# Decayed keys turned by VectorE and moved by transfers in a hybrid RG-LRU and HGRN2 block

**Profile.** The page is one execution under the profiler, slowest core; times in us unless marked ns, Lnnn a source line. Parts: engine busy times, 40 slices in busy tenths (PEclk is TensorE's granted clock), DMA queues, the critical chain, the costliest instruction groups (busy, mean ns, idle before and its releaser), DMA issues.

```text
span 411.2 us, 4704 instructions; the slowest of 8 cores (409.5 to 411.2 us)
## 1 busy us (share of the span) xinstructions
PE 401.8 (98%) x1918; PEld 334.3 (81%) x1918; DVE 235.1 (57%) x254; ACT 250.9 (61%) x243; POOL 57.1 (14%) x99
## 2 busy tenths in 40 slices
PE   8999999999999999999999999999999999999994
PEld 7887878888888888888888888888887888889783
DVE  3796887497696338456254242551443439388742
ACT  4893757776996287794275752960975317247521
POOL 1011781020111001000501201201100100000000
PEclk9999999999999999999999999999999999999998
DMA  7963929659359576545897999499695509727201
GB/s 206 328 238 103 210 46 226 140 95 311 99 84 214 163 153 146 125 88 104 217 180 209 226 194 264 108 208 241 144 210 155 104 3 303 212 98 215 93 0 51
DMA packets 11541, 66.94 MB, mean 163 GB/s; under 512 B 1664, under 2 KB 2176, under 8 KB 5376
## 3 DMA queue, kind: packets, MB, share of 16 engines
q0 software_dynamic: 7488, 50.33, 53.0%
q1 hardware_dynamic: 3888, 16.30, 13.1%
q10 hardware_dynamic: 144, 0.00, 0.0%
HBM read 66.11 MB, written 0.52 MB: 162 GB/s over the span
## 4 chain that ended last, share of the span: by engine, by line
PE 87%; DMA 7%; ACT 4%; issue 1%; DVE 0%; SPq 0%; DVEq 0%; ACTq 0%
PE prod L1361 29%; PE prod L1373 21%; PE mix L1422 11%; PE mix L1373 8%; PE prod L1313 5%; PE prod L1548 4%; DMA lo<-pairs 3%; PE mix L1313 2%; DMA WO<-w_out 2%; DMA R<-xT 1%; PE mix L1460 1%; ACT lo L583 1%; PE mix L1447 1%; PE mix L1438 1%; ACT WOh L832 1%
## 5 line engine op out<-in xcount | busy, mean ns | idle before, releaser
L1361 PE MATMUL prod<-xh,hi 128*128 128x512 f32 x208 | 81.6, 392 | 0.0
L1361 PE MATMUL prod<-xh,lo 128*128 128x512 f32 x208 | 81.0, 390 | 0.0
L1361 PE MATMUL prod<-xl,hi 128*128 128x512 f32 x208 | 81.0, 389 | 0.0
L583 ACT ACTIVATE lo<-hi 128x2048 fp32r<-128x2048 f32 x22 | 41.5, 1904 | 18.9 <-DMA hi<-pairs 18.9
L1373 PE MATMUL prod<-hi,xh 128*128 128x512 f32 x128 | 50.5, 394 | 0.4 <-DMA lo<-pairs 0.4
L1373 PE MATMUL prod<-lo,xh 128*128 128x512 f32 x128 | 49.9, 390 | 0.0
L1373 PE MATMUL prod<-hi,xl 128*128 128x512 f32 x128 | 49.8, 389 | 0.0
L1361 PEld LDWEIGHTS prod<-xh,hi 128*128 128x128 f32 x208 | 39.1, 188 | 8.4 <-DVE TH L913 0.4
L1361 PEld LDWEIGHTS prod<-xh,lo 128*128 128x128 f32 x208 | 39.0, 188 | 8.2
L1361 PEld LDWEIGHTS prod<-xl,hi 128*128 128x128 f32 x208 | 39.1, 188 | 7.8
L568 ACT ACT_TABLE_LOAD x27 | 34.6, 1283 | 1.7 <-PEq L1639 1.2
(11 more groups left out here) (235 smaller groups left out, 739.1 us busy)
## 6 DMA issues: line engine op xcount, KB each, us to landing
hi<-pairs POOLq DMA_DIRECT2D x22, 1024.0 KB, 6.5
lo<-pairs POOLq DMA_DIRECT2D x22, 1024.0 KB, 9.7
WO<-w_out SPq DMA_DIRECT2D x4, 2048.0 KB, 10.5
gwh<-gates POOLq DMA_DIRECT2D x4, 512.0 KB, 6.7
gwl<-gates POOLq DMA_DIRECT2D x4, 512.0 KB, 5.1
XC<-xT SPq DMA_DIRECT2D x3, 512.0 KB, 14.2
R<-xT SPq DMA_DIRECT2D x4, 256.0 KB, 6.1
I<-xT SPq DMA_DIRECT2D x2, 512.0 KB, 8.9
```

The lines of the kernel that those rows point to most:

```text
L583: A(lo[i][:], hi[i][:], ACT.Copy, scale=-1.0).then_inc(minus_high, 1)
L1361: ins = M(product(g)[:, half * HALF:(half + 1) * HALF], w[:, i % 2, k], u[:, half, k], start=(first and k == 0), stop=(last and k == KD - 1))
```

**Starting point.**

| what | value |
|---|---|
| time, median of 3 | 414.06 us (413.73 to 414.58) |
| profiled execution, its own time | 412.88 us |
| its span on the slowest core | 411.2 us |
| TensorE busy | 401.8 us, 98% |
| VectorE busy | 235.1 us, 57% |
| ScalarE busy | 250.9 us, 61% |
| DMA engines busy, 200 to 280 us | 0.87 |
| ScalarE copy of the turned keys, one | 0.92 us |

**Reference program.**

```python
u = rmsnorm(h, pre_norm_w)                      # 1024 x 1024
p = u @ w_in                                    # 1024 x 6144
lru_x, lru_gate, q, f_raw, v, hgrn_gate = split(p)
f = lb + (1 - lb) * sigmoid(f_raw)              # forget gate, 8 heads of 128
k = 1 - f; g = log(f)
# per head, over the tokens in chunks:
state = exp(b_last) * state + sum_s (k * exp(b_last - b))[s, :] v[s, :]   # b = cumsum(g)
o = (silu(q) * exp(b)) @ state + masked scores @ v
y = concat(rg_lru(conv(lru_x)) * silu(lru_gate), rmsnorm(o) * silu(hgrn_gate))
out = h + rmsnorm(y @ w_out)
```

**Modification.** VectorE turns each 32x32 block of the decayed keys in place of TensorE's transposes, writing into SB; SyncE then issues 16 transfers for each head, each of 32 partitions by 224 elements, which put the blocks into the right partition group. `state` reads the keys of token block c from the moved tile with a stride of seven elements. ScalarE's copies are gone. The fourth keys tile is LF and not SB. The scan of the next head waits for the moves of the last. The tiles V 4 and V 5 take the second half of their contraction first.

```diff
-        KE = [KEt[0][:], KEt[1][:], GT1[:, 0:HIST], SB[:, 0:HIST]]
+        KE = [KEt[0][:], KEt[1][:], GT1[:, 0:HIST], LF[:]]
+        def keys_chunk(h, c):
+            return keys_tile(h).rearrange("p (k c) -> p c k", c=NHT)[:, c]
+        def moved(h):
+            return keys_moved, 16 * (P // TURN) ** 2 * (h + 1)
@@ SyncE
+                def move_keys(h):
+                    sp.wait_ge(keys_turned, h + 1)
+                    if 2 <= h < 6:
+                        sp.wait_ge(state_done, h - 1)
+                    elif h == 6:
+                        sp.wait_ge(gate_transposed, 2)
+                    n = HIST // (P // TURN)
+                    for i in range(P // TURN):
+                        for q in range(P // TURN):
+                            sp.dma_start(keys_tile(h)[TURN * q:TURN * (q + 1), n * i:n * (i + 1)],
+                                         SB[TURN * i:TURN * (i + 1), n * q:n * (q + 1)]).then_inc(keys_moved, 16)
+                for h in range(NH):
+                    move_keys(h)
@@ ScalarE
-                        act.wait_ge(keys_transposed, h)
+                        act.wait_ge(keys_turned, h)
-                    A(keys_tile(h), mix[0][:, 0:HIST], ACT.Copy).then_inc(keys_by_token_ready, 1)
@@ VectorE
-                        dve.wait_ge(decayed_keys_ready, h)
+                        dve.wait_ge(*moved(h - 1))
                     V_.tensor_tensor_scan(SB[:, HIST - 1::-1], ones_row(), LF[:, HIST - 1::-1], 0.0, ...)
                     TT(LF[:], K[:, 0:HIST], SB[:, 1:HIST + 1], ALU.mult).then_inc(decayed_keys_ready, 1)
+                    dve.wait_ge(decayed_keys_ready, h + 1)
+                    V_.transpose(SB[:, 0:HIST].rearrange("p (q a c) -> p c q a", q=P // TURN, a=TURN),
+                                 LF[:].rearrange("p (c q a) -> p c q a", q=P // TURN, a=TURN)).then_inc(keys_turned, 1)
@@ TensorE
-                def keys_t(h, free):
-                    pe.wait_ge(decayed_keys_ready, h + 1)
-                    pe.wait_ge(*free)
-                    for c in range(NHT):
-                        ins = nc.tensor.transpose(mix[0][:, c_[c]], LF[:, c_[c]], ident[:])
-                    ins.then_inc(keys_transposed, 1)
                 def state(h, o, free):
-                    pe.wait_ge(keys_by_token_ready, h + 1)
+                    pe.wait_ge(*moved(h))
...
-                        ins = M(o, keys_tile(h)[:, c_[c]], history_values(c, c_[h % 4]), ...)
+                        ins = M(o, keys_chunk(h, c), history_values(c, c_[h % 4]), ...)
...
-                keys_t(6, (keys_by_token_ready, 6))
-                values(4)
-                keys_t(7, (keys_by_token_ready, 7))
-                values(5)
+                values(4, (1, 0))
+                values(5, (1, 0))
```

More of the change, by code:

```diff
@@ L37 @@
 SUB = 8
+TURN = 32
 CW, CB, BA, BX, LAM, LB0, LB1, GN = 0, 4, 5, 6, 7, 8, 9, 10
@@ L262, in build @@
         hist_decay_ready, keys_ready, decayed_keys_ready = sems("hist_decay_ready keys_ready decayed_keys_ready")
-        keys_transposed, keys_by_token_ready, state_done, state_read = sems(
-            "keys_transposed keys_by_token_ready state_done state_read")
+        keys_turned, keys_moved, state_done, state_read = sems("keys_turned keys_moved state_done state_read")
         own_sums_ready, diff_ready, exps_ready, operands_ready = sems("own_sums_ready diff_ready exps_ready operands_ready")
@@ L770, in _ @@
                     table(SIGMOID)
-                    if h:
-                        keys_by_token(h - 1)
                     forget_gate(h)
@@ L817, in exps @@
                         A(e[:], Dt[1][:], ACT.Exp, scale=1.0 if n == 7 else -1.0).then_inc(exps_ready, 1)
-                keys_by_token(7)
                 for n in range(2, 5):
@@ L1365, in slab, with by_token @@
                     ins.then_inc(prod_done, 1)
-                def by_token(out_, c, n, half):
+                def by_token(out_, c, n, half, order=(0, 1)):
                     wh, wl = [wide(t_) for t_ in slot(n)]
@@ L1373, in by_token, with value_tile @@
                             ins = M(out_, u[:, c // 4, 4 * half + k, t], w[:, k],
-                                    start=(half == 0 and k == 0 and u is xh and w is wh),
-                                    stop=(half == 1 and k == 3 and w is wl))
+                                    start=(half == order[0] and k == 0 and u is xh and w is wh),
+                                    stop=(half == order[1] and k == 3 and w is wl))
                     return ins
-                def value_tile(m, i, halves=(0, 1)):
+                def value_tile(m, i, halves=(0, 1), order=(0, 1)):
                     g, grp = JOB["V", m], m // 4
-                    if i == 0 and halves[0] == 0:
+                    if i == 0 and halves[0] == order[0]:
                         pe.wait_ge(*job_free(g))
@@ L1384, in value_tile, with values @@
                         wait_low(pe, ENTRY["V", 2 * grp + half])
-                        ins = by_token(prod[g % 2][:, i * GW:(i + 1) * GW], 2 * (m % 4) + i, PAIR["V", 2 * grp + half], half)
-                    if i == 1 and halves[-1] == 1:
+                        ins = by_token(prod[g % 2][:, i * GW:(i + 1) * GW], 2 * (m % 4) + i, PAIR["V", 2 * grp + half], half, order)
+                    if i == 1 and halves[-1] == order[1]:
                         ins.then_inc(prod_done, 1)
                     return ins
-                def values(m):
-                    value_tile(m, 0)
-                    value_tile(m, 1)
+                def values(m, order=(0, 1)):
+                    value_tile(m, 0, order, order)
+                    value_tile(m, 1, order, order)
                 def gate_group(j):
@@ L1446, in state @@
                     for c in range(NHT):
-                        ins = M(o, keys_tile(h)[:, c_[c]], history_values(c, c_[h % 4]),
+                        ins = M(o, keys_chunk(h, c), history_values(c, c_[h % 4]),
                                 start=(c == 0), stop=(c == NHT - 1))
@@ L1485, in _ @@
                 slab("F", 1)
-                keys_t(0, (queries_ready, 1))
                 gate_group(2)
                 slab("F", 2)
-                keys_t(1, (keys_by_token_ready, 1))
                 state(0, st0, (quarter_read, 2))
                 slab("F", 3, lambda: gate_group(3))
-                keys_t(2, (keys_by_token_ready, 2))
                 state(1, st0, (state_read, 1))
                 slab("F", 4)
-                keys_t(3, (keys_by_token_ready, 3))
                 state(2, st0, (state_read, 2))
-                transposed(GT[1], (gate_silu_ready, 2), (keys_by_token_ready, 4))
+                transposed(GT[1], (gate_silu_ready, 2), (queries_ready, 1))
                 slab("F", 5, lambda: gate_group(4))
-                keys_t(4, (hgrn_gate_ready, 1))
                 state(3, st0, (state_read, 3))
                 slab("F", 6)
-                keys_t(5, (keys_by_token_ready, 5))
                 slab("F", 7)
-                keys_t(6, (keys_by_token_ready, 6))
-                values(4)
-                keys_t(7, (keys_by_token_ready, 7))
-                values(5)
+                values(4, (1, 0))
+                values(5, (1, 0))
                 gate_group(5)
@@ L1516, in _ @@
                 value_tile(6, 0, [1])
-                transposed(GT[2], (lru_silu_ready, 1), (keys_by_token_ready, 8))
+                transposed(GT[2], (lru_silu_ready, 1), (hgrn_gate_ready, 1))
                 level(3)
```

**After the run.** Change in run time: +16.2%.

The changed kernel takes 480.86 us (479.2 to 483.59) against 413.89 us: a ratio of 1.162, 95% interval 1.157 to 1.168, 67 us slower. Some executions of a kernel fall into a slower state of the chip, and every ratio here is taken from the others.

The account below looks back on a forecast made before the run. TensorE was taken to bound the kernel; a 17 us loop a head would put the last scan 13 us later, of which slack and lead hide 8, so 5 us slower: 419 us, range 407 to 436.

Parts of the forecast that it names:

- What bounds the kernel: Around the change TensorE sets the pace: 98% busy, with one stop of 0.4 us before the last values.
- the eight turns: TensorE's transposes of the decayed keys, seven products each: 0.77 us a head, so 6.2 us leave the path.
- no copy of ScalarE's is on the path: ScalarE loses eight copies of 0.92 us, none of them on the path.
- The loop: Scan h+1 overwrites SB and waits until head h has left it: 15.5 us a head, 17 us beside weight loads.
- The block turn: VectorE's turn of the decayed keys should cost about 1.1 us, as another VectorE pass over that tile.
- The sixteen issues: 16 transfers a head on one queue take some 7.2 us, from two issues that took 0.90 us.
- the landing: A head's last transfer lands about 3 us later, like a lone small one; weight loads add 1 to 2 us.
- What hides the delay: Of the last scan's 13 us delay, 8 us do not reach the total, leaving 5 us slower.
- slack behind the last scan: The last weight load, needed by gate group 5, goes out at 321.4 for 335.15; 3 us guessed as slack.
- the first heads' lead: The lead of the first heads may hide 5 us of the last scan's delay.
- The other side: Moves take 9 us or less, the loop stays under TensorE's pace: about 409 us; faster by over 0.2%: 0.32.
- The case of a move behind weight loads for 15 us: If the moves queue behind weight packets for 15 us, the time is above 430 us.

**Why the direction was right and the time wrong.**

The change makes the kernel 67 us slower because the next head's scan must wait until 16 transfers have emptied SB. That loop takes 24.6 us a head where the same kernel without transfers and with adjacent reads needs 14.4, and the last scan, and what waits for it, is 66.9 us late. When the same transfers read a tile that no scan writes, some 424 us were measured.

| step, by the measured ratios | us against before |
|---|---|
| value halves swapped alone | -1.2 |
| TensorE's turns and ScalarE's copies gone, VectorE's turns in, halves swapped, no transfers, adjacent reads | -4.3 |
| and the stride of seven in the states' reads | +8.1 |
| and the 16 transfers a head, from a tile that nobody waits to write | +10.7 |
| and the wait of the next scan for them: the change | +67.2 |

The fourth row is uncertain by some 3 us, since single executions of that kernel lay between 421.6 and 430.9 us; the loop's share is 53 to 60 us by that interval, and still 50 us against the slowest of them. The third row holds, on the slowest cores, about 3.5 us of a lower granted clock at the end beside the reads themselves; the slowest cores of the row above lose as much to the wait for the output weights, so the difference of 12.3 us is still what the reads cost on cores with neither (12.1 us).

**What bounds the kernel, and the removal.** The prediction said that TensorE bounds it and that the eight turns are 6.2 us of its path, though its sum for 419 us did not count on them. Right in kind, and right in size on some cores: without transfers and with adjacent reads the fastest core had 403.3 us against 409.5. The slowest core gained 3.6 us and the kernel 4.0, 1.1 of which the swap of the halves gives by itself. On that core the gate products started 4.9 us earlier: the low half of the value weights landed 1.3 us earlier only, since the high half goes out when slab F 5 frees the tile and the low half lands 26 us later; the swapped halves gave 2.8 us of other work to do before it, and one turn of 0.8 us behind it was gone. Then the output weights landed 3.4 us earlier only, and TensorE waited for them. The prediction also held that no copy of ScalarE's is on the path. One is, in the chain ahead of that low half:

```profile
286.99 0.54 ACT KEt L666
```

Its removal brought little: from the end of slab F 5 to the issue of the low half it took 12.1 us before and 11.8 us after, as VectorE's scaling stands in the place of turn and copy.

**The loop.** The prediction named the right mechanism: scan h+1 overwrites the tile SB and waits until the moves of head h have left it, 15.5 us a head, 17 us beside the weight loads. This is the step that failed, in three of its terms. The block turn was taken as another pass of 1.1 us and took 1.9. The sixteen issues were taken as 7.2 us, from issues of 0.45 us for loads out of HBM, and took 0.59 us each and 0.05 us between, 9.4 us in a head that met nothing and 10.9 on average. And the landing was taken as 3 us plus 1 to 2 for the weight loads; 3.0 us is right for the one head without them, but the average was 7.6 us and the longest 16.8. Together: 24.6 us and not 17, and a last scan 67 us late and not 13.

With four transfers of the same total size the kernel took 446.0 us, 35 us less: twelve issues less a head, against a landing that grew to 22.4 us at most. With four transfers of a quarter of the total size it took 422.2 us, 24 us less again, at the same number of issues. So the moves do not merely wait a fixed time: the more a move brings, the longer it is beside weight loads. The Trainium skill ("DMA: Bandwidth & Descriptors", Queues, rings and completion order) says that each engine takes turns between its queues, a packet at a time. By that rule a move of fewer packets has fewer turns to wait for between those of the weight loads, and the runs agree: the move of the second head, from the end of its turn to the next scan, fell from 24.9 to 12.8 us when its bytes and pieces were quartered. They do not tell bytes from pieces.

**What hides the delay.** The prediction let 8 of the 13 us vanish, 3 in slack behind the last scan and 5 in the first heads' lead. The weight load that depends on the last scan did have slack: the gate products came 13.3 us behind the scan and not 18.9, 5.6 us less. But the tail that follows grew by 5.9 us. Its four states took 12.8 us with the stride, where before 6.2 us of them ran within a wait for the output weights:

```profile
432.91 12.82 PE prod L1453 x56
```

So 66.9 - 5.6 + 5.9 = 67.2 us: nothing was hidden in the end. The last scan is late by the whole of seven loops, and with a loop 10 us a head longer than the rest TensorE stood still from the second head on.

**What was not seen at all.** The states read the moved keys with a stride of seven elements, in the diff and in no term of the sum. It doubles the products of the states from 0.22 to 0.44 us, and with it alone the kernel without transfers went from 409.3 to 421.6 us: 12.3 us, twice the 6.2 us that the removal was credited with. Even with no transfers at all the kernel that reads so is slower than the one before, 421.6 us against 413.3. The Trainium skill ("SBUF — State Buffer", Door 1: The DMA port swizzle) tells of 16-byte lines and of a penalty for each access that goes on to a new one; a stride of 28 bytes does so at every element, and the load of 0.327 us against 0.192 agrees.

**The other side.** The strongest way to a faster time was moves of 9 us or less. The shortest took 12.6, and that head met a DMA share of 0.14. The case of a move behind weight loads for 15 us was named, with above 430 us as its time. That came in one head of seven, whose last transfer landed after 16.8 us; on average the landing took 7.6 us, and the issues took more than it.

**What to carry to other kernels.**

Work taken off the bounding engine pays only if what replaces it can run behind it: a transfer between two steps that share one buffer is a loop, and its period is what the steps, all issues and the landing add up to, next to loads that keep the engines full. Count the issues at the price that this kind of transfer shows, give the source of a move a buffer that the next step does not write (that alone brought 481 us down to some 424, still above 414), and allow a transfer beside heavy loads several times the landing of a lone one (16.8 us at worst here, 3.0 us without them). Read the access pattern of every operand that the change touches: a layout that saves a pass may be paid for at each read.

**What the runs showed of the hardware.**

- Loading a stationary operand of 128x128 float32 took 0.327 us with a stride of seven elements and 0.192 us with adjacent ones, and the pitch of the products behind it went from 0.22 to 0.44 us. The skipped elements cost, not the DMA behind them: it was the same with no such transfer in the kernel.
- An issue on SyncE of 32 partitions by 224 elements from SBUF to SBUF took 0.59 us (0.51 at least, 1.68 at most), one of 2 MB from HBM 0.33 us. Four times as many partitions at the same width took no longer (0.586 us).
- Transfers of 28 KB issued beside weight loads landed 16.8 us after their issue at worst, the best of all 128 transfers after 1.7 us.
- A turn of 32x32 blocks over 128x896 float32 took 1.87 us against 1.09 us for a product of two such tiles. It writes with a stride of seven elements; whether the stride or the operation makes it so was not tried.
- Where TensorE stood still for parts of a stretch, the granted clock there went down with it: 0.85 from 240.6 to 267.4 us, between its two levels of 1.2 and 2.4 GHz, and 1.00 in the stretch before, where it was busy throughout. The kernel whose transfers read another tile, with its gaps mostly gone, had 0.98 to 1.00 on every core.
- The clock can also fall with TensorE busy throughout: in the strided kernel without transfers it was 0.81, between the two levels, from 390 to 400 us on core 2 and 1.00 on core 5, at the same work, and cost that core and three others some 3.5 us. What lowered it stays open.
